# Three fp32 output projections by seven block products in place of eight, and a TensorE program without a loop for the HGRN heads

## What was changed

`out_projection` is written anew. Rows in pairs of tiles and 512 columns make a unit; a unit's matrix product is cut into 2 by 2 blocks and computed by seven products of half the contraction length, each 128 rows by 256 columns (the Winograd form of Strassen's scheme). VectorE makes the sums of blocks that go in (`X`, `Y` for the rows, `T1` to `T4` for the weights, the latter once for every four units) and combines the seven results with nine small additions per unit. ScalarE copies the first product out of PSUM. In the two projections with 4 chunks the last two chunks go to the place of `M.ht`, and the residual rows are loaded after the weights (after chunk `n0 + 1`, where that has not been sent, after all chunks otherwise). In `hgrn_heads` TensorE calls its `body` for all 16 heads in a Python loop; the other engines keep their loops. (`zt_flat` and `ht_flat` are only moved up in the file.)

```diff
@@ -589,57 +597,223 @@
 
 
 
     sem = M.semaphore
     rows_in = sem(f"{tag}_residual_in")
-    summed, added, sq = sem(f"{tag}_summed"), sem(f"{tag}_added"), sem(f"{tag}_squares")
-    cols = CHUNK_W // kt
+    p1_mm, p2_mm, p3_mm, p4_mm, p5_mm, p6_mm, p7_mm = (sem(f"{tag}_p{j}_summed") for j in range(1, 8))
+    kept, sq = sem(f"{tag}_p1_copied"), sem(f"{tag}_squares")
+    late_in = [sem(f"{tag}_late_weights_{j}") for j in range(2)]
+    row_sums, w_sums, mixed = sem(f"{tag}_row_sums"), sem(f"{tag}_weight_sums"), sem(f"{tag}_blocks_summed")
+    kh, cols = kt // 2, CHUNK_W // kt
     chunks = D // cols
+    c = Cut(M.scr[:, TT * D:2 * TT * D])
+    TS = [c(kh * 256, kh) for _ in range(3)]
+    X, Y = (c(kh * P, kh) for _ in range(2))
+    c = Cut(M.gain_row)
+    KEPT = [c(256) for _ in range(3)]
+    U3 = c(256)
+    UNITS = TT
+    def place(n):
+        if kt == KI and n - n0 >= 2:
+            return ht_flat(M)[:, CHUNK_W * (n - n0 - 2):CHUNK_W * (n - n0 - 1)]
+        return M.ring[:, n % 2, :]
+    def b_blocks(u):
+        g = u // (TT // 2)
+        if kt == KI:
+            l, r = (place(n0 + 2 * g + j).rearrange("p (k n) -> p k n", k=kt) for j in range(2))
+        else:
+            w = place(n0 + g).rearrange("p (k n) -> p k n", k=kt)
+            l, r = w[:, :, 0:256], w[:, :, 256:512]
+        return l[:, 0:kh], r[:, 0:kh], l[:, kh:kt], r[:, kh:kt]
+    def a_blocks(u):
+        t = 2 * (u % (TT // 2))
+        i, j = slice(t * P, (t + 1) * P), slice((t + 1) * P, (t + 2) * P)
+        return zt[:, 0:kh, i], zt[:, kh:kt, i], zt[:, 0:kh, j], zt[:, kh:kt, j]
+    def banks(u):
+        return [bank(M, 4 * (u % 2) + j)[:, 0:256] for j in range(4)]
+    def rows(u, i, n):
+        g, p = divmod(u, TT // 2)
+        return M.h[:, 2 * p + i, 512 * g + 256 * n:512 * g + 256 * (n + 1)]
     with nc.Block() as block:
         @block.sync
         def _(sp):
-            for t in range(TT):
-                sp.dma_start(M.h[:, t, :], residual[t * P:(t + 1) * P, :]).then_inc(rows_in, 16)
-            for c in range(chunks):
-                if n0 + c not in M.sent:
-                    dma_chunk(sp, M, W, n0 + c, (n0 + c) % 2, w_out[c])
+            for n in range(n0, n0 + chunks):
+                if n in M.sent:
+                    continue
+                if n - n0 < 2:
+                    dma_chunk(sp, M, W, n, n % 2, w_out[n - n0])
+                else:
+                    sp.dma_start(place(n), w_out[n - n0]).then_inc(late_in[n % 2], 16)
+                if n == n0 + 1:
+                    for t in range(TT):
+                        sp.dma_start(M.h[:, t, :], residual[t * P:(t + 1) * P, :]).then_inc(rows_in, 16)
+            if n0 + 1 in M.sent:
+                for t in range(TT):
+                    sp.dma_start(M.h[:, t, :], residual[t * P:(t + 1) * P, :]).then_inc(rows_in, 16)
+            if chunks == 4:
+                for j in range(2):
+                    sp.wait_ge(late_in[j], 16)
+                sp.wait_ge(W.used, n0 + chunks)
+                for j in range(2):
+                    sp.sem_inc(W.loaded[j], 16)
             for n, src in prefetch:
                 dma_chunk(sp, M, W, n, n % 2, src)
 
+        def loaded(eng, n):
+            if kt == KI and n - n0 >= 2:
+                eng.wait_ge(late_in[n % 2], 16)
+            else:
+                W.wait(eng, n)
         @block.tensor
         def _(pe):
-            for c in range(chunks):
-                n = n0 + c
-                W.wait(pe, n)
-                w = slot_view(M, n % 2, kt, cols)
-                for t in range(TT):
-                    u = c * TT + t
-                    if u >= 8:
-                        pe.wait_ge(added, u - 7)
-                    for k in range(kt):
-                        last = nc.tensor.matmul(bank(M, u % 8)[:, 0:cols], lhsT=zt[:, k, t * P:(t + 1) * P],
-                                                rhs=w[:, k, :], start=k == 0, stop=k == kt - 1)
-                    last.then_inc(summed, 1)
-                pe.wait_ge(summed, (c + 1) * TT)
-                pe.sem_inc(W.used, 1)
+            def p1(u):
+                if u % (TT // 2) == 0:
+                    loaded(pe, n0 + u // (TT // 2) * chunks // 2)
+                if u >= 2:
+                    pe.wait_ge(mixed, 9 * (u - 2) + 1)
+                block_product(nc, banks(u)[0], a_blocks(u)[0], b_blocks(u)[0]).then_inc(p1_mm, 1)
+            def p2(u):
+                pe.wait_ge(kept, u + 1)
+                block_product(nc, banks(u)[0], a_blocks(u)[1], b_blocks(u)[2], True).then_inc(p2_mm, 1)
+            p1(0)
+            p1(1)
+            p2(0)
+            for u in range(UNITS):
+                _, _, _, A22 = a_blocks(u)
+                _, T1, _, B22 = b_blocks(u)
+                T2, T3, T4 = TS
+                _, b, c, d = banks(u)
+                t = 4 * (u // (TT // 2))
+                pe.wait_ge(row_sums, 4 * u + 1)
+                pe.wait_ge(w_sums, t + 1)
+                if u >= 2:
+                    pe.wait_ge(mixed, 9 * (u - 2) + 8)
+                block_product(nc, d, X, T1).then_inc(p5_mm, 1)
+                pe.wait_ge(row_sums, 4 * u + 2)
+                pe.wait_ge(w_sums, t + 3)
+                block_product(nc, c, Y, T3).then_inc(p7_mm, 1)
+                pe.wait_ge(row_sums, 4 * u + 3)
+                block_product(nc, b, X, T2).then_inc(p6_mm, 1)
+                if u + 2 < UNITS:
+                    p1(u + 2)
+                pe.wait_ge(w_sums, t + 4)
+                pe.wait_ge(mixed, 9 * u + 3)
+                block_product(nc, c, A22, T4, True).then_inc(p4_mm, 1)
+                pe.wait_ge(row_sums, 4 * u + 4)
+                pe.wait_ge(mixed, 9 * u + 4)
+                block_product(nc, d, X, B22, True).then_inc(p3_mm, 1)
+                if u + 1 < UNITS:
+                    p2(u + 1)
+            pe.wait_ge(p3_mm, UNITS)
+            pe.sem_inc(W.used, chunks)
 
         @block.vector
         def _(dve):
+            tt = nc.vector.tensor_tensor
+            def first_row_sums(u):
+                A11, _, A21, A22 = a_blocks(u)
+                if u:
+                    dve.wait_ge(p3_mm, u)
+                tt(X, A21, A22, ALU.add).then_inc(row_sums, 1)
+                tt(Y, A11, A21, ALU.subtract).then_inc(row_sums, 1)
+            def t1(u):
+                B11, B12, _, _ = b_blocks(u)
+                n = u // (TT // 2)
+                loaded(dve, n0 + (n + 1) * chunks // 2 - 1)
+                loaded(dve, n0 + n * chunks // 2)
+                tt(B12, B12, B11, ALU.subtract).then_inc(w_sums, 1)
+            def t2_t3(u):
+                B11, T1, _, B22 = b_blocks(u)
+                n = 4 * (u // (TT // 2))
+                dve.wait_ge(w_sums, n + 1)
+                tt(TS[0], B22, T1, ALU.subtract).then_inc(w_sums, 1)
+                dve.wait_ge(w_sums, n + 2)
+                tt(TS[1], TS[0], B11, ALU.subtract).then_inc(w_sums, 1)
+            def t4(u):
+                tt(TS[2], b_blocks(u)[2], TS[0], ALU.subtract).then_inc(w_sums, 1)
+            first_row_sums(0)
+            t1(0)
+            t2_t3(0)
+            t4(0)
             dve.wait_ge(rows_in, 16 * TT)
-            for c in range(chunks):
-                for t in range(TT):
-                    u = c * TT + t
-                    dve.wait_ge(summed, u + 1)
-                    h = M.h[:, t, c * cols:(c + 1) * cols]
-                    nc.vector.tensor_tensor(h, bank(M, u % 8)[:, 0:cols], h, ALU.add).then_inc(added, 1)
+            for u in range(UNITS):
+                A11, A12, _, _ = a_blocks(u)
+                a, b, c, d = banks(u)
+                u2, m = KEPT[u % 3], 9 * u
+                dve.wait_ge(p2_mm, u + 1)
+                tt(rows(u, 0, 0), rows(u, 0, 0), a, ALU.add).then_inc(mixed, 1)
+                dve.wait_ge(p5_mm, u + 1)
+                dve.wait_ge(row_sums, 4 * u + 1)
+                tt(X, X, A11, ALU.subtract).then_inc(row_sums, 1)
+                if u == 1:
+                    t1(TT // 2)
+                dve.wait_ge(kept, u + 1)
+                dve.wait_ge(p6_mm, u + 1)
+                tt(u2, u2, b, ALU.add).then_inc(mixed, 1)
+                dve.wait_ge(p7_mm, u + 1)
+                dve.wait_ge(mixed, m + 2)
+                tt(U3, u2, c, ALU.add).then_inc(mixed, 1)
+                dve.wait_ge(mixed, m + 3)
+                tt(U3, U3, d, ALU.add).then_inc(mixed, 1)
+                dve.wait_ge(row_sums, 4 * u + 3)
+                tt(X, A12, X, ALU.subtract).then_inc(row_sums, 1)
+                dve.wait_ge(mixed, m + 4)
+                tt(rows(u, 1, 1), rows(u, 1, 1), U3, ALU.add).then_inc(mixed, 1)
+                if u == TT // 2 - 1:
+                    t2_t3(TT // 2)
+                dve.wait_ge(p4_mm, u + 1)
+                dve.wait_ge(mixed, m + 5)
+                tt(U3, u2, c, ALU.add).then_inc(mixed, 1)
+                dve.wait_ge(mixed, m + 6)
+                tt(rows(u, 1, 0), rows(u, 1, 0), U3, ALU.add).then_inc(mixed, 1)
```

(27 more changed lines are left out.)

## What the kernel has to compute

```python
def pool_mixer(h, w_in, w_grp, scale, w_out):
    ...
    return (m * jax.nn.silu(gate)) @ w_out          # (1024 x 2048) @ (2048 x 1024)

def hgrn2_mixer(h, w_in, lb, norm_g, w_out):
    ...
    o = hgrn2_chunk_scan(qc, kc, vc, bc)             # 16 heads of 128
    ...
    return (o * jax.nn.silu(gate)) @ w_out           # (1024 x 2048) @ (2048 x 1024)

h = h + y                                            # after each mixer
x = x + jnp.concatenate([o_att, o_conv, o_rwkv], axis=-1) @ w_out[l]   # (1024 x 1024) @ (1024 x 1024)
```

## Baseline

| | before |
|---|---|
| time, us (median, range) | 4301.23 (4298.37 to 4303.84) |
| profiled execution, us | 4299.68 |
| its span, us | 4297.7 |
| mean granted TensorE clock over the span | 0.937 |
| TensorE busy | 3824.5 us (89%) |
| VectorE busy | 1717.6 us (40%) |
| ScalarE busy | 788.6 us (18%) |

### Its profile

One profiled execution on the slowest core, in us unless ns is written; L12 is line 12 of the kernel. 1 busy time (PEld: TensorE's weight loads), 2 busy tenths in 40 slices (PEclk: granted clock), 3 DMA queues, 4 the chain that ended last, 5 costly groups with the idle time before them and its releaser, 6 DMA issues. The chain is left out here.

```text
span 4297.7 us, 50703 instructions
## 1 busy us (share of the span) xinstructions
PE 3824.5 (89%) x22070; PEld 2416.3 (56%) x22070; DVE 1717.6 (40%) x2256; ACT 788.6 (18%) x1046; POOL 145.6 (3%) x168
## 2 busy tenths in 40 slices
PE   6999999899999999989969975399997939999996
PEld 3444488445666666667854442298885424444442
DVE  4324400324776666670030875756554160000001
ACT  2000000212444434440020025111011100000001
POOL 0000000000000000000000000201110000000000
PEclk9999999999999999999989996599998959999998
DMA  3011111200000000002121102401101045877876
GB/s 129 30 49 49 39 59 40 79 35 30 30 31 31 30 30 26 21 21 79 40 93 39 39 20 74 138 22 38 39 20 70 35 165 228 317 310 304 328 288 223
DMA packets 83421, 393.79 MB, mean 92 GB/s; under 512 B 17936, under 2 KB 45840, under 8 KB 64656
## 3 DMA queue, kind: packets, MB, share of 16 engines
q1 hardware_dynamic: 78608, 373.91, 22.7%
q0 software_dynamic: 4608, 16.78, 1.5%
HBM read 344.00 MB, written 46.66 MB: 91 GB/s over the span
## 5 line engine op out<-in xcount | busy, mean ns | idle before, releaser
L931 PE MATMUL ps<-sb_ht,sb_ring 128*128 128x512 f32 x1664 | 733.0, 601 | 26.3 <-issue 20.1
L931 PEld LDWEIGHTS ps<-sb_ht,sb_ring 128*128 128x128 f32 x1664 | 319.8, 193 | 426.4 <-issue 426.4
L619 PE MATMUL ps<-sb_ring,sb_zt 128*128 128x256 f32 x2048 | 448.5, 383 | 11.6 <-PEq L154 9.8
L2524 PE MATMUL ps<-sb_zt,sb_scr 128*128 128x512 f32 x1024 | 442.4, 593 | 1.1 <-ACT sb_scr L2588 1.1
L619 PEld LDWEIGHTS ps<-sb_ring,sb_zt 128*128 128x128 f32 x2048 | 392.7, 192 | 68.4 <-issue 15.5
L2524 PEld LDWEIGHTS ps<-sb_zt,sb_scr 128*128 128x128 f32 x1024 | 194.9, 190 | 245.3 <-issue 244.0
L633 DVE TENSOR_TENSOR sb_scr<-ps,sb_scr 128x256 f32<-128x256 f32 (+1 forms) x80 | 38.3, 478 | 530.3 <-PE ps L619 485.9
L2524 PE MATMUL ps<-sb_ring,sb_scr 128*128 128x512 f32 x512 | 227.0, 597 | 13.0 <-ACT sb_scr L2575 7.0
L1034 PEld LDWEIGHTS ps<-sb_ring,sb_ht 128*128 128x128 f32 x2048 | 231.2, 192 | 7.6 <-issue 7.6
L1034 PE MATMUL ps<-sb_ring,sb_ht 128*128 128x128 f32 x2048 | 231.3, 275 | 0.0
L2614 DVE TENSOR_SCALAR sb_scr<-ps,sb_par 128x1024 f32<-128x1024 f32 x16 | 20.5, 1284 | 453.7 <-PE ps L2524 453.7
(11 more groups left out here) (381 smaller groups left out, 5083.9 us busy)
## 6 DMA issues: line engine op xcount, KB each, us to landing
sb_ring<-in_expert_gate SPq DMA_DIRECT2D x32, 2048.0 KB, 14.6
sb_zt<-in_expert_up SPq DMA_DIRECT2D x32, 2048.0 KB, 17.9
sb_zt<-in_expert_down SPq DMA_DIRECT2D x32, 2048.0 KB, 8.1
sb_ring<-in_hgrn_heads SPq DMA_DIRECT2D x16, 1536.0 KB, 6.6
sb_ring<-in_pool_in SPq DMA_DIRECT2D x8, 2048.0 KB, 8.4
sb_zt<-rwkv_operands SPq DMA_DIRECT2D x16, 768.0 KB, 5.1
sb_ring<-in_mix_in SPq DMA_DIRECT2D x5, 2048.0 KB, 8.2
sb_scr<-in_x SPq DMA_DIRECT2D x16, 512.0 KB, 7.4
```

What stands on the lines that cost most here:

```text
L619: last = nc.tensor.matmul(bank(M, u % 8)[:, 0:cols], lhsT=zt[:, k, t * P:(t + 1) * P], rhs=w[:, k, :], start=k == 0, stop=k == kt - 1)
L931: last = nc.tensor.matmul(M.ps[:, unit, half * 512:(half + 1) * 512], lhsT=w[:, k, cols], rhs=M.ht[:, k, half * 512:(half + 1) * 512], sta ...
L2524: last = nc.tensor.matmul(M.ps[:, unit, j * 512:(j + 1) * 512], lhsT=lhs[:, k, :], rhs=ww[:, k, :], start=k == 0, stop=k == KD - 1)
```

## Forecast, written ahead of the run

TensorE was taken to bound all four stretches; gains of 86 us less 23 for start stalls, 11 for stage ends and 8 for the clock gave 44 us, so 4257 us was predicted, range 4236 to 4277.

## On the chip

Run time went down by 1.7%.

The changed kernel takes 4228.33 us in the median of four runs (4225.71 to 4234.03), beside 4301.57 us for the kernel before: 0.9832 times its time, with a 95% interval of 0.9815 to 0.9849. It is 73 us faster.

What follows compares the result with a forecast made beforehand.

Steps and rivals of the forecast that it cites:

- The eighth of the work: Three output projections: seven products for eight take away an eighth of TensorE's work, 28 + 28 + 14 = 70 us.
- the sums and additions of a unit: Projection units: products cover each sum; if not, 24 units stall 4 us or more, near 4310 us; chance of slower 0.03.
- The loop: HGRN heads: writing out TensorE's loop removes five gaps of about 4 us; 16 of 20.1 us counted as gain.
- a VectorE that might give them back: HGRN heads: VectorE, which keeps its loop, may give some back, so only 16 of 20.1 us count.
- The stalls at the start of a projection: Before the sixth product, VectorE waits for residual rows: stalls of 11, about 5 and about 7 us, 23 in all.
- The stage ends: Projections: last two units lose 2 us a stage on uncovered additions, the tail gains 1.7 us a stage: 11 us.
- The clock: Whole kernel: a lower clock after the new stalls was allowed 8 us of loss.

## Review

### Why the forecast fell short by 29 us

The forecast of 44 us was wrong, and mostly for two of its terms: the gain from the loop over the heads was put at 16 us and was 31, and the stalls at the start of the projections were put at 23 us and were 11. The measured gain of 73 us has two causes. The output projections lost an eighth of TensorE's work and gave back 26 of these 70 us (10.8 us of stalls for the residual rows, 10.5 us at the stage ends, 4.4 us of lower clock): about 45 us. Writing out TensorE's loop over the heads took away five gaps (20.1 us) and the low clock behind them (12.7 us), of which some 2 us went back in other small gaps and waits: about 31 us. Each part was run alone: the loop written out with the old projections took 4272.6 us beside 4303.9 (31.3 us less), the new projections with the old loop 4264.6 beside 4304.9 (40.3 us less).

**The eighth of the work: right.** It was put at 70 us, 28 + 28 + 14, from TensorE's busy time, with a product at half the width taken to cost half the time. TensorE's busy time in the three stages fell from 561.4 to 495.6 us; an eighth of 561.4 is 70.2, and the 4.4 us that lack are products run at the lower clock in the first and third stage (granted 0.97 and 0.96 there). That the sums and additions of a unit, which VectorE makes, are covered by products held in all units but the first and the last two of a stage.

**The loop: the step that failed most.** Its gain was priced at its visible gaps, 20.1 us, less 4 us for a VectorE that might give them back. Both halves of this were wrong.
- A gap cost more than its length, because the clock granted after it was for some time the lower one. Besides the gaps, the same 1024 feature instructions of the heads took 457.2 us with the loop and 444.5 without, 12.7 us. With five pauses of 3.6 us and no loop, TensorE waiting for GpSimd at the same places, the kernel took 4258.5 us, 30 us more than the 4228.3 without them: 18.1 us of idle time, 12.4 us of slow instructions. The 12.7 us was there to be read beforehand: these matmuls of the heads stood at a mean of 606 ns, where the median of their line was 593, and the stretch's clock at 0.97.
- VectorE gave nothing back: TensorE's long wait for it in the heads was 14.4 us before and 14.3 after. VectorE was itself waiting for TensorE: its largest wait in total, 80 waits for scores, shrank from 128.5 to 98.4 us, by the 30 us that TensorE gained.
So the heads gained 30.7 us (961.1 to 930.4), and not 16: half of the miss. With the loop written out and the old projections the heads of the one trace gained 25.6 us (935.5), as 7.0 us of small gaps stood in the written-out code there and the products took 446.2 us; the median time still fell by 31.3.

The Trainium skill, "Runtime: NRT & Kernel Launch", section "Instruction fetch mechanics", says that when a taken branch leads to code outside the pages held at the engine, that code must be fetched before execution can go on. The traces agree in what they show: 12 more packets of 16 KB on the instruction queue with five edges, 4 more with two, and time that followed the edges (4241.9 us with two in place of five around the same twelve heads, where the full loop would have made it 4259). That the fetch is what fills the gap was not isolated. Nor is the gap one piece: with the old loop and the old projections there were 20.1 us at the five edges, with the old loop and the new projections there were 15.2 us at the five edges and 7.1 us at another place of the same body, and with two edges 5.6 and 4.3 us. Both places together make 4.0 to 5.0 us for each edge in the three traces.

**The stalls at the start of a projection: right in kind, twice too long.** They were put at 11, 5 and 7 us, which is rounded up from the forecast's own figures (rows in plus a sum, less TensorE's work: about 11, 4.3 and 5.6), and were 5.5, 1.9 and 3.4: 23 against 10.8 us. The residual rows behind 4 MB of weights landed after 23.1 us, not 27: alone, 4 MB had taken 13.7 us, and twice that was assumed, but the second 4 MB added only 9.4. And TensorE was busy longer before it needed them: the first three products ran in part at the lower clock, 12.3 us and not 10.5, so it stood ready at 19.2 us and not at 17.5. In the third stage, where the rows did land after 13.7 us, the same (7.9 us for three products, not 5.3) took 2.6 us off the stall. The forecast had counted time at the full clock for work that begins a stage behind a barrier. That the place of the rows in the order of loads caused the first stall was shown by loading the rows ahead of the late weights: 4219.6 us, the stall gone and the stage 9.3 us shorter.

**The stage ends: right.** 11 us were forecast for the last two units and the tail. The waits of the last two units were 2.4 us a stage (against 2.1 us of short waits in all three stages before), and from the last product to the next stage it was 1.8 us longer (2.3 before, 4.1 after, in the first projection; the mean of the three is the same): 3 x 2.4 - 2.1 + 3 x 1.8 = 10.5 us.

**The clock: the wrong sign.** 8 us were allowed for a lower clock after new stalls, without a working. The projections lost 4.4 us to it, but the heads won 12.7, so over the kernel the clock paid and did not cost. The Trainium skill, "TensorE: Matmul & The Clock Gate", section "What's actually happening", puts it as "the default state is throttled, and activity releases the throttle". The pauses agree: in the 10 us in which the first pause of 3.6 us ended the granted clock was 0.66, so TensorE ran in part at the lower of its two levels, and it was 1.00 again in the 10 us after.

Put together: 16 + 36 - 8 = 44 us had been forecast for heads, projections and clock; 30.7 + 44.6 = 75.3 us were measured there. Four smaller differences that nobody forecast take 1.6 us off: the start was 1.3 us longer, the second norm and gates 3.3 and the mixer 0.2 us, the last part 3.2 us shorter. The 3.3 us came with the new projections: this part took 216.5 and 215.7 us in the two kernels with the old ones, and 218.9 to 220.4 in the six with the new. For the reason the trace suggests that the gates' weights, 4 MB, now leave only when the projection is done (their first chunk at 751.5 us, 4 us before the stage ends; before, 58 us ahead of the end) and go out together with the 4 MB of rows that this norm stores; this is argued, and was not run by itself. The last part varied from 866.5 to 877.6 us over the kernels of this study, which do not differ there, so its 3.2 us are not put down to the change.

### What to carry to other kernels

A gap on the engine that bounds the kernel is to be priced with the slower instructions behind it. Here a gap of 3.6 to 4 us cost about 6, and the mean duration of one instruction beside the median of its kind shows that part before anything is changed. Before a gain is discounted for another engine, see for whom that engine waits: here it waited for the one that got faster, and followed it. And where a fast algorithm needs an operand earlier than its place in the queue allows, the loads are to be put in the order of first use: here that was worth 9 us in one stage.

### What the runs showed of the hardware

- A TensorE loop over a body of 848 matmul instructions had, at each way back, a gap of 2.6 to 4.3 us, and 12 packets of 16 KB more on the instruction queue for five ways back. In one of two traces with this body 7.1 us more of gaps stood inside it; with the body twice as large and two ways back there were 5.6 us at the edges, 4.3 us inside and 4 packets more.
- The written-out code was not free of such gaps: up to 2.0 us at a time, 3.5 and 7.0 us in all, in two kernels whose heads have the same instructions.
- A pause of 2.2 us lowered the granted clock in four cases of five, and cost then about 2.2 us besides itself; a pause of 3.6 us cost about 2.5 us in the mean of five. A gap of 2.8 us at an edge of the loop lowered it in one case of two. Where the clock fell, the loss depended little on the length of the pause; when it falls is open.
